# A two-layer recurrent trunk with mixture-of-experts layers: column-group sums for the query and key norms, norms and head rows spread by transfers, coefficients spread in 2 KB runs, another order of the first chunk's products, and the shared down weights loaded ahead of routing

## The chip, the cores and the metric

The kernel is one program on one core of a Trainium2 chip. TensorE (PE) multiplies matrices out of SBUF into PSUM, VectorE (DVE), ScalarE (ACT) and GpSimd (POOL) work element by element, and SyncE (SP) issues most transfers to a set of 16 DMA engines. The metric is the device time of one execution in microseconds; lower is better.

## The reference

The input is x, 256 tokens of 1024 float32 channels, with 16 meta tokens put before it: T = 272 tokens. Two layers follow, each a mixer and a mixture of experts, each with its residual and layer norm.

- Layer 0's mixer projects h by one matrix of 6160 columns. It has two halves. One is a gated linear recurrence over positions. The other is a gated delta rule with 8 heads of 128: queries and keys go through a causal convolution of width 4, SiLU and a norm, `t * rsqrt(sum(t * t) + eps)` over the 128 channels of a head; keys are scaled by a per-token, per-head beta; decays g are summed along each chunk of tokens; inside a chunk a unit lower triangular system of `kb @ k.T * decay` is solved; and a state of 128x128 per head is carried over the chunks. Both halves go through one output projection.
- Layer 1's mixer is a diagonal complex state space model of 64 groups (S5), whose input coefficients are worked out from its parameters on the chip.
- The mixture of experts: 64 experts of width 256, 8 for each token, chosen by a sigmoid router with group limits, and one shared expert that all tokens use. All 64 experts' weights, 3 MB each, are read in each layer.

## The kernel before

Activations stand transposed, channels on partitions and the 272 tokens along the free dimension. A float32 matmul is two passes of TensorE and two records in the trace. The program is a row of blocks, and all engines meet at the end of each block.

**in_projection** (0 to 207 us in the trace). TensorE goes through 48 tiles of 128 output columns (`IN_ORDER`), 8 matmuls of 128x128 by 272 columns each (L371). Tiles 0 to 31 are in turn a key or query tile and a tile that is only copied, tiles 32 to 47 values and the recurrence's input. SP loads the 512 KB of a tile's weights into a ring of 8 slots: `load(n)` waits until tile n-8 is done (L302). ACT starts the convolution of each key, query, value or input tile from its PSUM bank and DVE adds three taps (L541, L543); tile n uses the bank of the tile four places before it, so TensorE waits for DVE if that is far behind.

For each of the 16 key and query tiles ACT squares it (L447), TensorE sums the squares over partitions by one matmul with a 128x128 matrix of ones (L386), which leaves the sum on every partition, ACT takes the root (L455), and DVE inverts it (L559) and multiplies (L560). After eight of the later tiles (`spread_at`) TensorE spreads one head's row of decays G and of beta over 128 partitions, with a one-hot matrix `sel8` (L398, L399); ACT copies the decays to `gb` and DVE multiplies keys by beta into `kb_o` (L555). Beside it POOL works out the S5 weights. For those, SP stores a table of coefficients to DRAM (L331) and loads it back in eight transfers, each spread over 16 partitions in runs of 64 floats (L337). At the end SP loads `lru_w`, 2 MB, once tile 43 is done (L341). Then TensorE computes the first three gates of the recurrence (L228), which need it.

**group_mixers** (207 to 345 us): the other gates, decay matrices, then a list of 32 work items `(level, set)` for the triangular inverses. Item i is `off_times_x(i)` (L732 to L742) and, one item later, `products(i)` (L758, L765), small matmuls of 64x64 and 16x16, with an ACT copy and DVE subtractions between. Level 0 is items 0 to 4, the joining level items 28 to 31. The products of the first chunk of 16 tokens are put among the items:

```
early = {22: new_values, 25: state, 28: outputs}
for i in range(len(work)):
    off_times_x(i)
    for half in range(2):
        if i - half in early:
            early[i - half](half)
    if i >= 1:
        products(i - 1)
solve_rhs(2)
products(len(work) - 1)
solve_rhs(3)
```

After them come `project(0, 0)` (L850), the two large chunks and the rest of the output projection. SP loads the first experts' weights when the sixth `outputs` is done.

**norm_and_route** and the expert loop, once in each layer. In norm_and_route TensorE, ACT and DVE work out the routing, POOL stores the rows and asks for the first two gathers. In layer 0 SP loads the shared expert's down weights (1 MB) first, waits for the first gather to be asked, then for `ordered`, and loads an expert. In layer 1 it waits until the first gather has landed, then for `ordered`, loads the expert and then the shared down weights (L1287). In the expert loop the weights of 64 experts stream through six slots, while TensorE does gate and up (L1895), down (L1950) and the way back to the tokens.

## Time and profile before

| | us |
|---|---|
| median of 3 runs | 1526.09 |
| lowest, highest | 1524.43, 1526.24 |
| the profiled execution | 1527.0 |
| its span | 1525.2 |
| TensorE busy in the span | 1439.5 (94%) |
| VectorE busy | 648.8 (43%) |
| mean granted TensorE clock | 0.98 |

The span is the time from the first instruction to the last on the core; 1.8 us of the execution lie around it. A busy share is an average over stages. The granted clock is a share of 2.4 GHz: 1.00 is 2.4 and 0.50 is 1.2. The DMA share is the mean busy share of the 16 DMA engines.

### The profile page before, as it was taken

The page shows a single profiled execution, that of the slowest core. Times are in us where ns is not written, and L with a number is a line of the kernel's source. Part 1 is how long each engine was busy: PE and PEld are TensorE (multiplying, and loading weights), DVE is VectorE, ACT ScalarE, POOL GpSimd, SP SyncE. Part 2 cuts the span into 40 slices and gives each one's busy share as a digit, 9 for nine tenths or more (in the row PEclk, how much of TensorE's full clock was granted, in tenths as well). Part 3 has the DMA queues.
Part 4 walks back from the last instruction along what each step waited for, and adds up shares of the span by engine and source line. Part 5 has one row for each costly group of instructions (what it writes and reads, how often), then busy time and mean ns, then how long its engine had stood idle before and what let it go on. Part 6 is the DMA issues. An engine that isn't in the chain of part 4 may idle for free. (4 is left out here: it accounts for less than half of the span.)

```text
span 1525.2 us, 24355 instructions
## 1 busy us (share of the span) xinstructions
PE 1439.5 (94%) x9430; PEld 847.1 (56%) x9430; DVE 648.8 (43%) x1463; ACT 338.3 (22%) x714; POOL 250.3 (16%) x331
## 2 busy tenths in 40 slices
PE   8999998999899899999998999988989999999986
PEld 6888768887555455454453467863434444434422
DVE  2767558632532344344342358063233333333324
ACT  3755454320410111111111030141001111111111
POOL 5779625301100000000000000011000000000000
PEclk9999999899999999999999999999999999999999
DMA  8669462049599999999999984849999999999996
GB/s 286 212 197 229 167 179 76 2 171 383 214 417 425 423 422 425 420 419 418 416 425 422 412 319 154 359 184 371 418 424 424 425 424 422 418 423 421 426 419 249
DMA packets 98832, 512.38 MB, mean 336 GB/s; under 512 B 36996, under 2 KB 38084, under 8 KB 59804
## 3 DMA queue, kind: packets, MB, share of 16 engines
q1 hardware_dynamic: 88892, 481.75, 79.7%
q0 software_dynamic: 9824, 29.05, 5.0%
q8 instruction: 78, 1.28, 0.3%
q14 instruction: 38, 0.31, 0.1%
HBM read 508.85 MB, written 17.10 MB: 345 GB/s over the span
## 5 line engine op out<-in xcount | busy, mean ns | idle before, releaser
L1895 PE MATMUL banks<-upper,e_xgT 128*64 128x512 f32 (+1 forms) x880 | 193.7, 606 | 7.3 <-issue 6.5
L371 PE MATMUL banks<-hT,dense_ring 128*128 128x272 f32 x768 | 183.9, 398 | 5.2 <-DMA dense_ring<-in_w_in 5.2
L1467 POOL DMA_INDIRECT x_xg<-rows_dram,x_idx x54 | 53.5, 991 | 803.5 <-DVE x_idx L1459 781.7
L2108 DVE TENSOR_TENSOR e_ac<-e_sl,banks 128x256 f32<-128x256 f32 x54 | 22.7, 421 | 371.7 <-ACT e_sl L2024 371.7
L1895 PE MATMUL banks<-experts,e_xgT 128*64 128x512 f32 (+1 forms) x720 | 172.6, 611 | 5.7 <-issue 5.4
L371 PEld LDWEIGHTS banks<-hT,dense_ring 128*128 128x128 f32 x768 | 146.7, 192 | 38.6 <-DMA dense_ring<-in_w_in 5.2
L1895 PEld LDWEIGHTS banks<-upper,e_xgT 128*64 128x64 f32 (+1 forms) x880 | 65.1, 130 | 126.9 <-issue 126.9
L1895 PE MATMUL banks<-dense_ring,e_xgT 128*64 128x512 f32 (+1 forms) x288 | 126.8, 593 | 0.0
L2024 ACT ACTIVATE e_sl<-banks 128x256 f32<-128x256 f32 x54 | 20.8, 385 | 472.5 <-PE banks L1895 472.5
L1950 PE MATMUL banks<-dense_ring,e_aT 128*64 128x512 f32 (+1 forms) x304 | 113.3, 611 | 3.4 <-DVE acc L2078 2.8
L1915 PE MATMUL banks<-x_sg,route_consts 128*128 128x272 f32 x432 | 104.3, 393 | 0.5 <-DVE acc L2093 0.5
L1895 PEld LDWEIGHTS banks<-experts,e_xgT 128*64 128x64 f32 (+1 forms) x720 | 55.9, 130 | 86.2 <-issue 86.2
L2122 DVE COPY route_consts<-banks 128x512 f32<-128x512 f32 x54 | 37.4, 692 | 149.0 <-PE banks L1950 149.0
L1950 PE MATMUL banks<-experts,e_aT 128*64 128x512 f32 (+1 forms) x360 | 89.7, 602 | 11.0 <-DMA dense_ring<-in_moe_down 5.9
L1950 PE MATMUL banks<-upper,e_aT 128*64 128x512 f32 (+1 forms) x360 | 91.4, 624 | 8.8 <-DMA dense_ring<-in_moe_down 6.8
L1913 PE MATMUL banks<-route_consts,x_sg 128*128 128x512 f32 x216 | 97.5, 594 | 0.8 <-DVE acc L2090 0.8
L2073 DVE TENSOR_TENSOR acc<-acc,banks 128x272 f32<-128x272 f32 x208 | 89.8, 438 | 9.5 <-PE banks L1915 6.4
L1915 PEld LDWEIGHTS banks<-x_sg,route_consts 128*128 128x128 f32 x432 | 80.0, 190 | 17.4 <-issue 1.7
L2078 DVE TENSOR_TENSOR acc<-acc,banks 128x512 f32<-128x512 f32 x100 | 68.8, 688 | 25.8 <-PE banks L1913 23.3
L1872 PEld LDWEIGHTS banks<-ident,x_xg 128*128 128x128 f32 x432 | 46.2, 141 | 47.5 <-issue 47.5
L1895 PE MATMUL banks<-x_gate_up,e_xgT 128*64 128x512 f32 (+1 forms) x160 | 70.5, 593 | 2.0 <-DMA experts<-in_moe_gate_up 1.8
L541 DVE SCALAR_TENSOR_TENSOR upper<-banks,conv_w,upper 128x271 f32<-128x271 f32 x64 | 31.9, 498 | 75.3 <-ACT upper L431 61.7
(462 smaller groups left out, 2067.6 us busy)
## 6 DMA issues: line engine op xcount, KB each, us to landing
upper<-in_moe_gate_up SPq DMA_DIRECT2D x43, 2048.0 KB, 22.2
experts<-in_moe_gate_up SPq DMA_DIRECT2D x34, 2048.0 KB, 21.7
upper<-in_moe_down SPq DMA_DIRECT2D x43, 1024.0 KB, 17.9
experts<-in_moe_down SPq DMA_DIRECT2D x43, 1024.0 KB, 17.4
dense_ring<-in_moe_down SPq DMA_DIRECT2D x38, 1024.0 KB, 19.4
dense_ring<-in_moe_gate_up SPq DMA_DIRECT2D x18, 2048.0 KB, 21.8
upper<-in_moe_gate_up SPq DMA_DIRECT2D x24, 1024.0 KB, 18.0
dense_ring<-in_w_in SPq DMA_DIRECT2D x47, 512.0 KB, 4.8
```

Source lines behind the costliest of these rows:

```text
L371: mm = pe.matmul(ps[g % 4][:, 0:T], slot[:, n % SLOTS_IN, c, :], hT[:, c, :], start=(c == 0), stop=(c == DC - 1))
L541: step.done(dve.scalar_tensor_tensor(out=dst[:, j:], in0=src[:, 0:T - j], scalar=w(j), in1=dst[:, j:], op0=ALU.mult, op1=ALU.add))
L1467: pool.indirect_dma_start(out=ex["xg"][:, i % 2, :], out_offset=None, in_=mem["rows_dram"], in_offset=bass.IndirectOffsetOnAxis(ap=ex["idx ...
L1872: mm = pe.transpose((t0b, t1b)[c // 4][:, (c % 4) * P:(c % 4 + 1) * P], xg[:, i % 2, c * P:(c + 1) * P], ident[:])
L1895: mm = pe.matmul(gub[e * n:(e + 1) * n, :], xgT[:, i % 2, c, e * n:(e + 1) * n], gate_up_weights(mem, j)[:, c, :], start=(c == 0), stop=(c ...
L1913: pe.matmul(cb[m][:], sg[:, i % 4, tokens], ys[:, columns], start=True, stop=True).then_inc(cmm, 1)
L1915: pe.matmul(cb[m % 4][:, 0:W], ys[:, m * P:(m + 1) * P], sg[:, i % 4, :], start=True, stop=True).then_inc(cmm, 1)
L1950: mm = pe.matmul(yb[e * n:(e + 1) * n, :], aT[:, f, e * n:(e + 1) * n], down_weights(mem, j)[:, f, h * BLOCK:(h + 1) * BLOCK], start=(f == ...
L2073: dve.tensor_tensor(acc[:, m, 0:W], acc[:, m, 0:W], cb[m % 4][:, 0:W], ALU.add).then_inc(addd, 1)
L2078: dve.tensor_tensor(total[:, tile, columns], total[:, tile, columns], cb[m][:], ALU.add).then_inc(addd, 1)
L2108: dve.tensor_tensor(ac[:], sl[:], gub[:, FF:], ALU.mult).then_inc(mul, 1)
L2122: dve.tensor_copy(ys[:, BLOCK:], y1b[:]).then_inc(ye1, 1)
```

## The change

In in_projection the squares of four tiles are kept, and four matmuls with 32 columns of ones put their sums into the four 32-row groups of one PSUM bank, after tiles 9, 17, 25 and 33. One root on ACT and one reciprocal on DVE serve four tiles. SP stores rows 0, 32, 64 and 96 of the result to DRAM and loads them back spread over 128 partitions, 544 KB, into a half of `kb_o` or `gb`, and DVE multiplies four tiles at once, at tiles 16, 22, 38 and 42. The head rows of beta and decays go to DRAM and back too, 1088 KB each; DVE multiplies four heads by beta at tiles 40 and 44. `sel8` and its load are gone. The S5 coefficients are stored in two transfers and come back in runs of 2 KB. In group_mixers four matmuls of 384 columns, whose result nothing reads, are put before items 1 to 4, and the first chunk's products get other places. In layer 1's norm_and_route the shared down weights are the first load, and SP waits for two gathers to be asked in place of one landed.

```diff
+                def spread_rows(dst, rows):
+                    n = rows.shape[0]
+                    return sp.dma_start(dst.rearrange("p h t -> p (h t)"),
+                                        rows.rearrange("h t -> (h t)").unsqueeze(0).broadcast_to([P, n * T]))
+                def store_norms(g):
+                    sp.wait_ge(inverted, g + 1)
+                    sp.dma_start(k["norms_dram"][g], root[0:P:QUAD]).then_inc(rows_out, 16)
+                def spread_norms(g):
+                    sp.wait_ge(rows_out, norms_out[g])
+                    if g > 0:
+                        sp.wait_ge(rows_in, norms_in[g] - 16)
+                    spread_rows(norms[g], k["norms_dram"][g]).then_inc(rows_in, 16)
...
                     if n == 30:
                         sp.wait_ge(moved, 2)
-                        sp.dma_start(k["s5_cf_dram"].rearrange("b a x m -> a b (x m)"),
-                                     cf_rows.rearrange("j x m -> j (x m)")).then_inc(kept, 16)
+                        for g in range(2):
+                            sp.dma_start(k["s5_cf_dram"][g],
+                                         cf_rows[:, :, STATES * g:STATES * (g + 1)]).then_inc(kept, 16)
                     if n == 32:
...
                         for i in range(8):
-                            src = k["s5_cf_dram"].rearrange("b a x (g s) -> b g (a x) s", g=2)[i // 2, i % 2]
-                            sp.dma_start(smem["s5_wide"][16 * i:16 * i + 16].rearrange("p a x s -> p (a x) s"),
-                                         src.unsqueeze(0).broadcast_to([16, DC * 2 * STEP, STATES])).then_inc(spread, 16)
+                            src = k["s5_cf_dram"][i % 2].rearrange("(a b) x s -> b a (x s)", b=4)[i // 2]
+                            sp.dma_start(smem["s5_wide"][16 * i:16 * i + 16].rearrange("p a x s -> p a (x s)"),
+                                         src.unsqueeze(0).broadcast_to([16, DC, 2 * STEP * STATES])).then_inc(spread, 16)
+                    if n >= 20 and n % 8 == 4:
+                        store_norms(n // 8 - 2)
+                    if n >= 20 and n % 8 == 5:
+                        spread_norms(n // 8 - 2)
+                    if n == 30:
+                        sp.wait_ge(decayed, 1)
+                        sp.wait_ge(decay_exp, 4)
+                        sp.dma_start(k["heads_dram"][0], beta).then_inc(rows_out, 16)
+                        sp.dma_start(k["heads_dram"][1], G).then_inc(rows_out, 16)
+                    if n == 31:
+                        sp.wait_ge(rows_out, heads_out)
+                        sp.wait_ge(normed, 2)
+                        spread_rows(kb_o, k["heads_dram"][0]).then_inc(rows_in, 16)
+
+                sp.wait_ge(normed, 4)
+                spread_rows(gb, k["heads_dram"][1]).then_inc(rows_in, 16)
                 sp.wait_ge(proj_done, place(N - 5) + 1)
                 sp.dma_start(ring[:, 0], k["lru_w"]).then_inc(mem["lru_w_ready"], 16)
...
-                    if n % 2 == 1 and 3 <= n < 35:
-                        i = n // 2 - 1
-                        pe.wait_ge(squared, i + 1)
-                        if i >= 2:
-                            pe.wait_ge(rooted, i - 1)
-                        pe.matmul(sums[i % 2][:, 0:T], ones[:], sq[:, i % 2, :], start=True, stop=True).then_inc(summed, 1)
-                    if n in spread_at:
...
-                        pe.matmul(to_g[:, 0:T], sel8[decay_rows, h, :], G, start=True, stop=True).then_inc(s_bc, 1)
-                        pe.matmul(to_beta[:, 0:T], sel8[0:HEADS, h, :], beta, start=True, stop=True).then_inc(s_bc, 1)
+                    if n in (9, 17, 25, 33):
+                        g = n // 8 - 1
+                        pe.wait_ge(squared, 4 * (g + 1))
+                        if g >= 2:
+                            pe.wait_ge(rooted, g - 1)
+                        for b in range(4):
+                            mm = pe.matmul(sums[g % 2][QUAD * b:QUAD * (b + 1), 0:T], ones[:, 0:QUAD], sq[:, b, :],
+                                           start=True, stop=True)
+                        mm.then_inc(summed, 1)
...
+                norms_at = (16, 22, 38, 42)
...
+                    if n in (10, 18, 26, 34):
+                        g = n // 8 - 1
+                        dve.wait_ge(rooted, g + 1)
+                        dve.reciprocal(root[:], root[:]).then_inc(inverted, 1)
+                    if n in norms_at:
+                        g = norms_at.index(n)
+                        dve.wait_ge(rows_in, norms_in[g])
+                        normal = qkv[:, 4 * g:4 * g + 4, :]
+                        dve.tensor_tensor(normal, normal, norms[g], ALU.mult).then_inc(normed, 1)
+                    if n in (40, 44):
+                        half = slice(n - 40, n - 36)
+                        dve.wait_ge(normed, 2)
+                        dve.wait_ge(rows_in, beta_in)
+                        dve.tensor_tensor(kb_o[:, half], kb_o[:, half], keys[:, half], ALU.mult)
+                dve.wait_ge(rows_in, decays_in)
...
-                early = {22: new_values, 25: state, 28: outputs}
+                hold_at = range(1, 5)
+                held = offmask[:].rearrange("p l t -> p (l t)")
+                early = {22: (new_values, 0), 23: (new_values, 1), 25: (state, 0), 27: (state, 1), 30: (solve_rhs, 2),
+                         31: (outputs, 0)}
                 for i in range(len(work)):
+                    if i in hold_at:
+                        pe.matmul(bank[2][:, 0:LEVELS * HALF], ident[:], held, start=True, stop=True)
                     off_times_x(i)
-                    for half in range(2):
-                        if i - half in early:
-                            early[i - half](half)
+                    if i in early:
+                        step_of_rest, which = early[i]
+                        step_of_rest(which)
                     if i >= 1:
                         products(i - 1)
-                solve_rhs(2)
+                solve_rhs(3)
                 products(len(work) - 1)
-                solve_rhs(3)
+                outputs(1)
...
-                    if i in (26, 27):
-                        state_in(i - 26)
+                    if i in (26, 28):
+                        state_in((i - 26) // 2)
...
             def _(sp):
-                if layer == 0:
-                    load_shared_down(sp, k, mem, layer)
-                    sp.wait_ge(asked, 1)
-                else:
-                    sp.wait_ge(ex["gathered"][0], 16)
+                load_shared_down(sp, k, mem, layer)
+                sp.wait_ge(asked, layer + 1)
                 sp.wait_ge(ordered, 1)
                 load_expert(sp, k, mem, layer, FIXED)
-                if layer > 0:
-                    load_shared_down(sp, k, mem, layer)
```

## Rows read from the trace of the kernel before

**Rows 1.** The page's head, busy time of the engines, all DMA packets.
```profile
span 1525.2 us, 24355 instructions
...
PE 1439.5 (94%) x9430; PEld 847.1 (56%) x9430; DVE 648.8 (43%) x1463; ACT 338.3 (22%) x714; POOL 250.3 (16%) x331
...
DMA packets 98832, 512.38 MB, mean 336 GB/s; under 512 B 36996, under 2 KB 38084, under 8 KB 59804
```

**Rows 2.** Windows of in_projection: stretch, length, busy of each engine, clock, DMA share, GB/s.
```profile
160.00:180.00 20.00, 20.00 (x90) 15.11 (x89) 9.36 (x19) 5.13 (x11) 18.50 (x16) 1.00 0.40 133
180.00:200.00 20.00, 20.00 (x91) 14.59 (x89) 7.74 (x18) 11.41 (x23) 0.99 (x2) 1.00 0.35 132
```

**Rows 3.** Groups of instructions, 0 to 206 us: busy us, mean ns, idle before.
```profile
L559 DVE RECIPROCAL qk_norms<-qk_norms 128x272 f32<-128x272 f32 x16 | 29.6, 1848 | 0.3
...
L386 PE MATMUL banks<-qk_squares,ones 128*128 128x272 f32 x32 | 10.1, 396 | 0.5 <-ACT qk_squares L447 0.5
...
L398 PE MATMUL banks<-beta_G,sel 8*128 8x272 f32 x16 | 5.8, 440 | 0.0
```

**Rows 4.** Timeline of TensorE in in_projection: start, us, records.
```profile
66.70 7.50 PE L371 MATMUL banks<-hT,dense_ring 128*128 128x272 f32 x32
74.04 0.62 PE L386 MATMUL banks<-qk_squares,ones 128*128 128x272 f32 x2
74.50 3.83 PE L371 MATMUL banks<-hT,dense_ring 128*128 128x272 f32 x16
...
169.30 0.49 PE L398 MATMUL banks<-beta_G,sel 8*128 8x272 f32 x1
...
169.96 3.93 PE L371 MATMUL banks<-hT,dense_ring 128*128 128x272 f32 x16
173.82 0.49 PE L398 MATMUL banks<-beta_G,sel 8*128 8x272 f32 x1
```

**Rows 5.** Timeline of TensorE in layer 0's expert loop.
```profile
435.22 7.07 PE L1895 MATMUL banks<-upper,e_xgT 128*32 128x512 f32 x64
```

**Rows 6.** DMA issues, 100 to 215 us: count, KB each, median us to landing.
```profile
upper<-s_cf_dram SPq DMA_DIRECT2D x8, 256.0 KB, 12.1
...
dense_ring<-in_lru_w SPq DMA_DIRECT2D x1, 2048.0 KB, 7.7
```

**Rows 7.** Timeline of SP's issues, 160 to 206 us.
```profile
186.63 0.33 SPq L341 DMA_DIRECT2D dense_ring<-in_lru_w  x1
```

**Rows 8.** Windows of group_mixers, at level 0 and at the joining level.
```profile
239.00:242.50 3.50, 1.82 (x48) 1.47 (x43) 3.47 (x7) 1.20 (x4) 2.74 (x4) 1.00 0.03 7
242.50:249.50 7.00, 5.35 (x97) 5.22 (x98) 4.25 (x10) 4.32 (x10) 5.04 (x7) 0.51 0.01 2
283.50:287.00 3.50, 3.50 (x58) 2.87 (x53) 2.17 (x6) 0.81 (x3) 0.10 (x1) 0.99 0.02 5
287.00:297.00 10.00, 10.00 (x70) 8.91 (x69) 5.74 (x12) 4.10 (x20) 0.76 (x1) 0.50 0.01 2
```

**Rows 9.** Timeline of TensorE, level 1 of the inverses.
```profile
246.16 1.09 PE L765 MATMUL banks<-route_consts,Y_near 64*64 64x64 f32 x16
247.01 1.09 PE L765 MATMUL banks<-Y_near,route_consts 64*64 64x64 f32 x16
...
249.96 0.64 PE L742 MATMUL banks<-upper,route_consts 64*64 64x64 f32 x16
250.43 0.64 PE L765 MATMUL banks<-route_consts,Y_near 64*64 64x64 f32 x16
```

**Rows 10.** Windows of both expert loops and of layer 1's routing.
```profile
1005.00:1020.00 15.00, 12.54 (x68) 8.48 (x67) 10.42 (x29) 9.76 (x20) 2.98 (x2) 1.00 0.03 14
...
1140.00:1450.00 310.00, 305.46 (x1380) 127.66 (x1378) 109.01 (x225) 41.88 (x95) 17.73 (x18) 0.99 1.01 423
...
400.00:880.00 480.00, 460.11 (x2402) 231.60 (x2404) 174.91 (x429) 59.39 (x135) 25.65 (x26) 0.98 1.01 418
```

**Rows 11.** Timeline of SP's issues after layer 1's routing.
```profile
1034.92 0.53 SPq L1287 DMA_DIRECT2D dense_ring<-in_sh_down  x1
```

More of the change, by code:

```diff
@@ L263, in in_projection @@
         beta, G, c8, eps = mem["beta_G"][0:HEADS], mem["beta_G"][decay_rows], mem["c8"], mem["eps"]
[L264 to L265 removed]
+        logit, keys, gb, kb_o = bd[decay_rows], qkv[:, 0:DC, :], mem["gb"], mem["kb_o"]
+        norms = (kb_o[:, 0:4], kb_o[:, 4:8], gb[:, 0:4], gb[:, 4:8])
+        decayed, rows_out, rows_in = sem("decays_done"), sem("head_rows_stored"), sem("head_rows_spread")
         squared, summed, rooted, normed = sem("qk_squared"), sem("qk_summed"), sem("qk_rooted"), sem("qk_normed")
+        inverted = sem("qk_inverted")
+        norms_out, norms_in = (16, 32, 80, 96), (16, 32, 64, 80)
+        heads_out, beta_in, decays_in = 64, 48, 96
         decay_in, decay_exp, act_step = sem("decay_in"), sem("decay_exp"), sem("inproj_act_step")
@@ L294, in in_projection @@
         cf_ps = mem["psum"][:, 6:8]
-        row_ps = ((cf_ps[:, 0], cf_ps[:, 1]), sums)
         slot = ring[:].rearrange("p i c n -> p (i c n)").rearrange("p (s c n) -> p s c n", s=SLOTS_IN, c=DC)
@@ L318, in _ @@
                     load(n)
-                for name in ("ident", "ident2", "offmask", "causal", "sel8", "lru_b", "lru_lam", "head_par", "norm_w",
+                for name in ("ident", "ident2", "offmask", "causal", "lru_b", "lru_lam", "head_par", "norm_w",
                              "ln_par", "eps"):
@@ L444, in _ @@
                         act.wait_ge(silu_done, i + 1)
-                        if i >= 2:
-                            act.wait_ge(summed, i - 1)
-                        act.activation(sq[:, i % 2, :], qkv[:, i, :], ACT.Square).then_inc(squared, 1)
-                    if n % 2 == 0 and 4 <= n < 36:
-                        i = n // 2 - 2
-                        act.wait_ge(summed, i + 1)
-                        if i >= 2:
-                            act.wait_ge(normed, i - 1)
-                        q = i // DC
-                        act.activation(nrm[:, i % 2, :], sums[i % 2][:, 0:T], ACT.Sqrt, scale=float(P) if q else 1.0,
+                        if i >= 4:
+                            act.wait_ge(summed, i // 4)
+                        act.activation(sq[:, i % 4, :], qkv[:, i, :], ACT.Square).then_inc(squared, 1)
+                    if n in (10, 18, 26, 34):
+                        g = n // 8 - 1
+                        act.wait_ge(summed, g + 1)
+                        if g > 0:
+                            act.wait_ge(rows_out, norms_out[g - 1])
+                        q = g // 2
+                        act.activation(root[:], sums[g % 2][:, 0:T], ACT.Sqrt, scale=float(P) if q else 1.0,
                                        bias=eps[:, q:q + 1]).then_inc(rooted, 1)
@@ L2957, in constants @@
         offmask[:, lv, :] = (row // (2 * b) == col // (2 * b)) & (row // b % 2 == 0) & (col // b % 2 == 1)
-    sel8 = np.zeros((BD_ROWS, HEADS, P), f)
-    for h in range(HEADS):
-        sel8[h, h, :] = 1.0
-        sel8[DECAY_ROW + h, h, :] = 1.0
     ex = np.arange(E)
@@ L3055 @@
     k["rows_dram"] = nc.dram_tensor("rows_dram", (T, D), F32, kind="Internal").ap()
-    for name, shape in (("s5_table_dram", (P, S5_TILES, 2, STEPS)), ("s5_cf_dram", (4, DC, 2 * STEP, P)),
+    for name, shape in (("s5_table_dram", (P, S5_TILES, 2, STEPS)), ("s5_cf_dram", (2, S5_TILES, 2 * STEP, STATES)),
+                        ("norms_dram", (4, 4, T)), ("heads_dram", (2, HEADS, T)),
                         ("s5_cb_dram", (P, S5_TILES, 2, QUAD)), ("s5_cw_dram", (STEP, P, S5_TILES, 2, QUAD)),
```

51 lines of the change are left out of this document (13 added, 38 removed).

## The prediction

> **What bounds the kernel now.** I read the page first: TensorE is busy 94% of the span, and 512 MB move at a mean of 336 GB/s [rows 1], so both are near a limit, though not everywhere the same one. The windows then give the bound stage by stage. In in_projection TensorE is busy 20.00 of 20.00 us in every window from 20 us to 200 us, the DMA engines at 0.32 to 0.40 late in it, VectorE and ScalarE with time over, and GpSimd is finished soon after 180 us, more than 20 us before the block ends at 207 [rows 2]. So a matmul that goes there is worth its full time. In both expert loops the DMA share is 1.01 at 418 and 423 GB/s [rows 10]: those loops last as long as their weights take. TensorE's savings inside them buy nothing, but each begins at an event of the stage before, so time gained ahead of a loop moves its whole stream. The reader is to see three kinds of stretch: bound by TensorE (in_projection), bound by TensorE at a clock that falls twice in group_mixers [rows 8], and bound by the stream.
>
> **Norm sums and head rows.** The timeline gives the pace: two tiles from 66.70 to 74.04 are 3.67 each; the ones matmul that follows takes to 74.50, 0.46 [rows 4]. Sixteen of those go: 7.4. The one wait for squares, 0.5, goes too [rows 3]. A head's pair of one-hot matmuls has its first records at the same time and takes 0.66 (169.30 to 169.96), and the tile after it takes 3.86 instead of 3.67 (169.96 to 173.82) [rows 4]: 0.85 a head, eight heads 6.8. Removed: 14.7.
>
> Added are four groups of four matmuls with 32 columns of weights. Can four column groups stream at once? In layer 0's loop 64 records of 128*32 with 512 columns take 7.07 us [rows 5], 0.11 each, where 272 columns at full width take 3.67/16 = 0.23: scaled to 512 columns, 0.43, four times 0.11. So yes, and a group's two passes are 0.46. The array changes its shape before and after, which the head pair pays too: its two passes are 0.46 and it costs 0.85 [rows 4]. I take 0.85, the nearest row, so 3.4 for four. The ends are 0.46 each, 1.8, and all four one after another, 4 x 0.46 + 0.4 = 2.2 each, 9.0. Net of this part: -11.3, from -12.9 to -5.7.
>
> What hides the rest. VectorE loses 12 reciprocals of 1.85 us [rows 3], ScalarE 12 roots; neither bounds TensorE. The new round trips are on SP and DMA. SP stores group g when it comes to load tile 20, 28, 36, 44, that is when tile 12, 20, 28, 36 is done, three tiles after the group's sums, so it does not stand there. The tightest is the second: its spread is issued when tile 21 is done and VectorE asks at tile 22. Behind that wait stand VectorE's taps of tile 24, whose bank TensorE needs for tile 28. So TensorE has tiles 22 to 27, 6 x 3.67 = 22 us, and the longest landing of this kind of spread in the trace is 12.1 [rows 6]. SP also waits for those norms before it spreads beta at tile 31's load, with eight slots of weights ahead: hidden. The spread of decays stands in SP's queue ahead of `lru_w`. That load was issued at 186.63 [rows 7] and took 7.7 [rows 6]; TensorE asks for it after four more tiles, 14.7. At the same rate, 2048 KB in 7.7, the 1088 KB before it take 4.1: 11.8 to 12.5 with the issues, so 2 us are left. If the spread took 12.1 [rows 6], `lru_w` would come at 19.8, and TensorE would stand 5.1.
>
> **Coefficients in 2 KB runs.** Of the 36996 packets under 512 bytes [rows 1] 8192 go, and 1024 of 2 KB come for them. The weights' loads behind them never held TensorE [rows 2], and GpSimd has 20 us to spare, and still about 9 when the block ends 11 earlier. Cost and gain 0. If the cover were gone, the landing of 12.1 is the most that it could give.
>
> **The held clock and the first chunk's products.** Between 242.5 and 249.5 the clock is 0.51, after a stretch in which TensorE was busy 1.82 of 3.50, waiting for VectorE [rows 8]. The four new matmuls stand in those gaps: 384 columns, 2 x 0.32 = 0.65 each by the pace above, 2.6 in all, and 1.68 of 3.50 was idle with more after it, since item 5 waits for VectorE whatever TensorE does. Cost 0, at most 2.6. At full clock, the five groups from 246.16 to 249.96 take 0.47 each instead of 3.80 together [rows 9]: 1.45. Half of the busy time, 5.35, is the top: 2.7. I take -1.5.
>
> The second fall, 287 to 297, is dearer: TensorE is busy 10.00 of 10.00 at 0.50 [rows 8], so the same work at 2.4 GHz takes 5.0. It was busy all of the 3.50 us before as well. What filled those was both `outputs` of the first chunk, 16 rows by 16, and small products. The change moves one behind item 31 and one behind the loop, puts `solve_rhs(2)`, which uses all rows and columns, between the joining items, and takes `state(1)` one item further from `state(0)`. Nothing in that stretch then stands as close together as the two `outputs` did. I take the clock as held: -5.0, with 0 as the other end. The work is the same, and `solve_rhs(2)` needs item 26 and the first state, both there by item 30. What is late next is the ScalarE roots of `outputs(1)`, but `project(0, 0)` and two `new_values` cover them.
>
> The Trainium skill (TensorE: Matmul & The Clock Gate, HAM oscillation) speaks against this part: it asks only that TensorE have no long idle gap, and by that the order of matmuls changes nothing. The trace disagrees for before, as the clock fell with no idle time ahead of it [rows 8]. By the rule the sum would be 5.0 higher.
>
> **Down weights.** In layer 1 they are issued at 1034.92 [rows 11], at the head of the saturated stream; after the change when the block starts, where the DMA share is 0.03 over 15 us [rows 10]. 1.05 MB at 423 GB/s is 2.5, and every later landing comes that much earlier. The other wait is no dearer: `ordered` comes after both gathers are asked. -2.5, or 0 if the stream is not what ends the loop.
>
> **Sum.** 11.3 + 1.5 + 5.0 + 2.5 = 20.3. The profiled execution took 1527.0, 1.8 around its span; 1506.7. The median of the runs is 0.9 lower, so 1505.8.
>
> **Rivals.** (A) The clock falls again around the joining level, by the amount of small matmuls that is left there. For it: items 28 to 31 themselves are small, and they ran at 0.50 without lifting it. Against: the full-array work now among them. 1505.8 + 5.0 = 1510.8. This is the case that the skill's rule above gives. (B) The column groups stream one by one or drain longer: up to 5.6 more, 1511.4; rows 5 speaks against. (C) The decays' spread delays `lru_w`: 5.1 more, 1510.9; one DRAM row read 128 times is not in the trace. (D) The down weights' move gives nothing: 1508.3; the saturated windows speak against. (E) Time gained ahead of the loops is swallowed by their streams, and only the 2.5 stay: 1523.6. Against: the first load waits for the sixth `outputs`, which moves along. (F) The other side: the same spread of decays takes so long that its stall eats all. TensorE stands from 14.7 us after tile 43; `lru_w` adds 7.7; so it decides when the spread takes over 14.7 - 7.7 + 20.3 = 27.3 us, and gives over 1529 beyond 30.5. That is 2.5 times the longest landing in the trace.
>
> **How the numbers follow.** Forecast 0.55, A 0.22, B 0.05, C 0.08, D 0.04, E 0.03, F 0.03. The time is the forecast's, 1505.8. The low end takes the group sums at 1.8 instead of 3.4 (-1.6), the first fall at 2.7 (-1.2) and 1.8 for the spread of the three runs: 1501. The high end takes A, B or C with a little on top: 1512. E, F and pairs of A to C are left out, under 2 in 10. No change can be told from one within 0.2%, 3 us. A to D and the forecast are faster, E just at the border: faster 0.94, same 0.03, slower 0.03.
>
> **What would show it.** The block of in_projection should end near 195.5 instead of 207, with no idle time of TensorE in it. Records of 128*32 after tiles 9, 17, 25 and 33 should start four at a time. The clock should be 1.00 from 230 to 330. SP's down load should stand before the gathers in layer 1. The prediction is wrong if TensorE waits for `lru_w` or for a bank, if the clock falls at the joining level, or if the loops begin earlier but do not end earlier.

## The result and the profile after

The changed kernel takes 1514.3 us, the median of 5 runs (1511.21 to 1516.94), and the kernel before took 1526.09 beside it (5 runs, 1524.12 to 1529.1): a ratio of 0.9924, 95% interval 0.9909 to 0.9938. That is 11.8 us less where I had forecast 20.3, and 2.3 us over the top of my range. The profiled execution took 1514.3 as well, 12.7 less than the one of before. Run again in another series the same kernel took 1512.12 (6 runs, 1509.06 to 1513.33), a ratio of 0.9907 (0.9888 to 0.9927).

The page of the changed kernel, head, busy engines and packets, against [rows 1]:

```profile
span 1512.4 us, 24220 instructions
...
PE 1427.0 (94%) x9406; PEld 834.3 (55%) x9406; DVE 623.5 (41%) x1433; ACT 299.5 (20%) x670; POOL 250.8 (17%) x331
...
DMA packets 93045, 516.70 MB, mean 342 GB/s; under 512 B 29458, under 2 KB 30578, under 8 KB 53762
```

7538 packets under 512 bytes went, of the 8192 that I had counted for the coefficients. In_projection, in three views of the changed kernel: the timeline of TensorE around a group of sums (start, us, records), the windows against [rows 2] (length, busy of PE, weight loads, DVE, ACT, POOL, then clock, DMA share, GB/s), and the groups against [rows 3]:

```profile
75.69 3.83 PE L404 MATMUL banks<-hT,dense_ring 128*128 128x272 f32 x16
79.45 0.67 PE L420 MATMUL banks<-qk_squares,ones 128*32 128x272 f32 x8
```

```profile
160.00:180.00 20.00, 20.00 (x89) 16.59 (x88) 12.62 (x20) 9.53 (x17) 18.58 (x15) 1.00 0.40 128
180.00:195.00 15.00, 14.66 (x64) 11.80 (x63) 7.18 (x13) 5.03 (x10) 1.49 (x2) 1.00 0.54 218
```

```profile
L575 DVE RECIPROCAL qk_roots<-qk_roots 128x272 f32<-128x272 f32 x4 | 7.4, 1852 | 1.5 <-ACT qk_roots L477 1.5
...
L420 PE MATMUL banks<-qk_squares,ones 128*32 128x272 f32 x32 | 2.7, 405 | 0.2 <-ACT qk_squares L469 0.2
```

A group of four sums starts eight records at once and holds TensorE for 0.60 us, from 79.45 to the next tile at 80.05; that tile's second record starts 0.34 after its first, where the later ones follow at 0.23, so a group costs 0.70. The block ends at 195.1 instead of 207.0. Group_mixers, windows of TensorE alone, against [rows 8]; what ran at the fallen clock in the kernel before runs in these two stretches, 12 us and more earlier:

```profile
230.00:242.00 12.00, 10.96 (x310) 1.00 0.02 4
...
270.00:290.00 20.00, 19.78 (x205) 1.00 0.01 2
```

The clock is 1.00 throughout. The first projection starts at 278.5 instead of 295.3, and layer 0's routing at 358.6 instead of 376.2: 17.6 us gained, of 17.8 forecast. So far the times are those that I had written. The loss is in layer 1's mixer, behind layer 0's expert loop. Its near terms are small matmuls (32 columns of weights), 128 records early and 128 late, with the layer norm's 16 sums between them. First the kernel before, then the changed one, timelines of TensorE (the value in brackets is the idle time before the records, and what ended it; "issue" is idle time for which the profile shows no reason):

```profile
897.13 1.46 PE L2599 MATMUL banks<-s_cw,dense_ring 128*32 128x32 f32 x128
898.52 3.70 PE L2717 MATMUL banks<-acc,ident 128*128 128x512 f32 x8
```

```profile
876.35 4.26 PE L1350 MATMUL banks<-s_ln_sq,ones 128*128 128x272 f32 x16
880.77 1.27 PE L2626 MATMUL banks<-s_cw,dense_ring 128*32 128x32 f32 x127 [0.17 <-issue]
886.94 0.21 PE L2626 MATMUL banks<-s_cw,dense_ring 128*32 128x32 f32 x1 [4.90 <-issue]
887.08 6.05 PE L2744 MATMUL banks<-acc,ident 128*128 128x512 f32 x8
```

The kernel before goes through its 128 late near terms (L2599, now L2626) in one row. The changed one does 127, stands for 4.90 us, and does the last. Then its eight turning records (L2717, now L2744) take 6.05 us instead of 3.70, at a fallen clock:

```profile
880.00:887.00 7.00, 1.93 (x131) 0.86 1.04 407
887.00:894.00 7.00, 7.00 (x38) 0.65 1.00 412
```

The kernel before has a fall of its own 20 us further on, 0.54 between 911 and 918, so part of this is only moved. From the late near terms to layer 1's routing the changed kernel takes 115.6 us (880.8 to 996.4) and the one before 111.0 (897.1 to 1008.1): 4.6 lost. The gain at layer 1's routing is 11.7, and at the end 12.7. The late near terms themselves start 16.3 earlier, 1.3 less than the routing's gain; the repeat shows that this varies (there they start 18.3 earlier). Over all the profiles the time from layer 0's routing to the late near terms is 518.5 to 523.0 us.

### The profile page after: what moved, and what is told of

Read it like the earlier page. It is cut to its first block and busy times, and to the rows that moved or that the text cites. A ratio compares the mean times of both kernels' runs of the same rounds, so it can differ in the third digit from the quotient of the medians.

```text
span 1512.4 us, 24220 instructions
## 1 busy us (share of the span) xinstructions
PE 1427.0 (94%) x9406; PEld 834.3 (55%) x9406; DVE 623.5 (41%) x1433; ACT 299.5 (20%) x670; POOL 250.8 (17%) x331
## 3 DMA queue, kind: packets, MB, share of 16 engines
q8 instruction: 77, 1.26, 0.3%
HBM read 513.15 MB, written 17.14 MB: 351 GB/s over the span
## 5 line engine op out<-in xcount | busy, mean ns | idle before, releaser
L404 PE MATMUL banks<-hT,dense_ring 128*128 128x272 f32 x768 | 179.7, 396 | 5.4 <-DMA dense_ring<-in_w_in 4.9
## 6 DMA issues: line engine op xcount, KB each, us to landing
upper<-in_moe_down SPq DMA_DIRECT2D x43, 1024.0 KB, 17.8
```

What stands on the lines that cost most here:

```text
L404: mm = pe.matmul(ps[g % 4][:, 0:T], slot[:, n % SLOTS_IN, c, :], hT[:, c, :], start=(c == 0), stop=(c == DC - 1))
```

## The experiments

All are built from the changed kernel, but for one that is built from the kernel before. Ratios are to the kernel before, run beside each. Line numbers move by 1 to 4 with each edit.

**1. The same kernel again.** No edit.

> The changed kernel unchanged. It ran at 1514.3, and its profile has TensorE standing 4.9 us at the last of the 128 near terms at the end of layer 0's expert loop, a stall that the kernel before doesn't have, and the clock at 0.65 to 0.83 for 13 us after it. Theory 1 (the stall belongs to this program: its instructions come late to TensorE there) expects it again at the same record, 4 to 6 us, and a time of 1512 to 1516. Theory 2 (a wait on data or on a transfer that the profile attributes badly) expects the same here. Theory 3 (one execution was disturbed) expects no idle time there, and the wait gone from the list, at about the same median.

1512.12, ratio 0.9907. Its timeline of TensorE:

```profile
878.84 1.28 PE L2626 MATMUL banks<-s_cw,dense_ring 128*32 128x32 f32 x127
884.84 0.21 PE L2626 MATMUL banks<-s_cw,dense_ring 128*32 128x32 f32 x1 [4.72 <-issue]
```

The stall stands at the same record. It belongs to the program and not to one execution: theory 3 (one execution was disturbed) falls.

**2. 32 small matmuls in idle time at the start.**

```diff
+for _ in range(32):
+    pe.matmul(mem["bank"][6][0:QUAD, 0:8], ones[:, 0:QUAD], ones[:, 0:8], start=True, stop=True)
 for n in range(N):
     if n == 4:
         pe.wait_ge(loaded, 48)
```

> 32 matmuls of 8 columns on constants are added at TensorE's start, in the 4.9 us in which it waits for its first operands; nothing else changes, so that each later instruction of TensorE stands 32 further on in its program. Theory 1 (late instructions, at a place given by the position in the program) expects the stall to leave the last of the near terms: it shows elsewhere, or falls where it is hidden; then the clock holds at 1.00 after the loop, inputs of layer 1's mixer begin 7 us earlier, and the time is 1506 to 1509. Theory 2 (data or a transfer) and theory 4 (the DMA queues' contention sets it, wherever the instructions stand) expect the same 4.9 us at the same record and 1513 to 1516.

1509.51 (six runs: 1502.20, 1502.66, 1508.91, 1510.11, 1511.34, 1512.22), ratio 0.9889 (0.9865 to 0.9913). In the profiled execution, which took 1502.2, the stall is gone:

```profile
877.31 1.30 PE L2628 MATMUL banks<-s_cw,dense_ring 128*32 128x32 f32 x128
878.53 3.70 PE L2746 MATMUL banks<-acc,ident 128*128 128x512 f32 x8
```

From the late near terms to the routing it takes 108.9 us (877.3 to 986.2). 64 records that compute nothing, 870 us earlier, take away a stall of 4.9 us. Neither a wait on data (theory 2) nor contention that hits this place whatever instructions stand there (theory 4) expects that: what counts is how many instructions stand ahead. But the median moved less than that one profile promises; the runs of this kernel lie in two groups, and I come back to that.

**3. The first chunk's products in their old places, and no held matmuls.** `early`, `solve_rhs` and `state_in` as before the change, and without the two lines

```diff
-if i in hold_at:
-    pe.matmul(bank[2][:, 0:LEVELS * HALF], ident[:], held, start=True, stop=True)
```

> The four held matmuls are left out and the first chunk's products stand where they stood before the change; all the rest is the changed kernel. My theory of this part: the clock falls twice again, as in the kernel before, near 242 to 250 and 287 to 297, each by half, and the first projection begins 6 to 7 us later than in the changed kernel: 6.5 us more in all if nothing later takes it up, 1520 to 1521. Rival (the skill-free one: the falls hung on when this work started or on what ran beside it, not on its order): clock 1.00 there and the same 1514. TensorE also has 4 instructions less, so the stall after layer 0's loop may move, which would show in its place and is counted apart.

1513.46, ratio 0.9916 (0.9897 to 0.9936): a miss of 7. Windows of TensorE:

```profile
232.00:236.00 4.00, 2.90 (x55) 0.50 0.00 0
...
268.00:272.00 4.00, 4.00 (x82) 1.00 0.00 0
272.00:276.00 4.00, 4.00 (x60) 0.88 0.00 0
276.00:280.00 4.00, 4.00 (x41) 0.50 0.02 4
```

Both falls are back, the second after TensorE had been busy all of the time, so the order of the products is what held the clock there (experiment 8 takes the two parts of the edit apart). Layer 0's routing begins at 364.1 instead of the repeat's 358.4, 5.7 later, and layer 1's at 998.0 instead of 993.2, 4.8 later. The medians are only 1.3 apart, within both intervals: at the end of the kernel the worth of the held clock cannot be told from nothing. Part of it is given back in layer 1's mixer, where the stall has changed place and is short:

```profile
878.23 0.70 PE L2627 MATMUL banks<-dense_ring 128*32 128x96 f32 x24 [0.44 <-PEq L1829]
879.31 2.35 PE L2627 MATMUL banks<-dense_ring 128*32 128x96 f32 x104 [0.37 <-issue]
...
886.68 3.27 PE L2742 MATMUL banks<-acc,ident 128*128 128x512 f32 x7
891.79 0.59 PE L2742 MATMUL banks<-acc,ident 128*128 128x512 f32 x1 [1.84 <-issue]
```

TensorE has 8 records less ahead of it (9398 on the page, not 9406), and the stall stands 8 records further on: one late near term, then seven turning records. The other stall, 0.37 behind the 24th early near term, is 104 + 16 + 128 + 7 = 255 records back, twice 128 within one. So there is a boundary every 128 records or, as each of these records has its weight load, every 256 instructions.

**4. Layer 1's shared down weights behind the first expert again.**

```diff
-load_shared_down(sp, k, mem, layer)
+if layer == 0:
+    load_shared_down(sp, k, mem, layer)
 sp.wait_ge(asked, layer + 1)
 sp.wait_ge(ordered, 1)
 load_expert(sp, k, mem, layer, FIXED)
+if layer > 0:
+    load_shared_down(sp, k, mem, layer)
```

> Layer 1's shared down weights are asked for behind the first expert's loads again, as before the change; the wait for the gathers' asking stays. If their 1.05 MB ahead of the stream are worth what the stream's rate says, the end comes 2.5 us later than the changed kernel's: ratio 1.0017. If they are worth what the two profiles show (the loop's share of the gain grew by 1.1), 1.1 later: 1.0007. If the stream isn't what ends the loop, 0.

1514.49 against 1512.12 for the repeat in the same series: 2.4 later. In the two profiles layer 1's routing begins at 993.1 and 993.2, and the executions take 1513.2 and 1511.1: 2.1. SP's queue in each, the repeat first:

```profile
993.20 0.33 SPq L1319 DMA_DIRECT2D dense_ring<-in_sh_down  x1
1016.48 0.34 SPq L1277 DMA_DIRECT2D x_gate_up<-in_moe_gate_up  x1
```

```profile
1017.46 0.35 SPq L1296 DMA_DIRECT2D dense_ring<-in_moe_down  x1
1017.85 0.58 SPq L1319 DMA_DIRECT2D dense_ring<-in_sh_down  x1
```

That is near what the stream's rate says for 1.05 MB, 2.5. But the two intervals overlap, and two profiles alone do not settle it either: from layer 1's routing to the end the kernel before takes 517.1, and the changed kernel 516.0 in both of its profiles, only 1.1 less. Over all fourteen profiles this stretch is 513.9 to 517.5 in the eleven with the early load, 515.6 in the mean, and 517.1, 517.2 and 518.3 in the three with the late one: 1.9 less, with a spread of nearly 4.

**5. The kernel before, with 52 small matmuls.** The edit of the second experiment, with 52.

> The kernel before, with 52 matmuls of 8 columns on constants added at TensorE's start, in the idle time before its first operands; nothing else. Counted from the first run's records: the stall stands between near terms 127 and 128 in the changed kernel, between the 7th and 8th of the eight turning records in the old order (8 records fewer ahead of it), and is gone with 64 records more; it recurs every 128 records. The kernel before has 24 records more than the changed one ahead of this place, so its boundary lies near near term 103, and 104 more records bring one to near term 127. Theory 1 (instructions come late at a boundary of 128 records when the 128 before it ran in 1.3 us and the DMA engines are full) expects a stall of 2 to 5 us within a few records of the last of the near terms, as in the changed kernel, in a kernel that never had it, and a time 2 to 6 us over that of before: ratio 1.001 to 1.004. The rival (something in the change itself, a wait or a transfer it moved, makes the stall) expects none and a ratio of 1.000.

1531.89 (7 runs, 1531.06 to 1534.0), ratio 1.0046 (1.0026 to 1.0065): slower, by 6.9 us.

```profile
896.41 2.56 PE L1320 MATMUL banks<-s_ln_sq,ones 128*128 128x272 f32 x10 [2.33 <-issue]
898.90 1.20 PE L2601 MATMUL banks<-s_cw,dense_ring 128*32 128x32 f32 x117
902.98 0.42 PE L2601 MATMUL banks<-s_cw,dense_ring 128*32 128x32 f32 x11 [2.88 <-issue]
```

The stall came into a kernel that had none over 0.2 us at its late near terms, 11 records from the end of the near terms, with another of 2.33 just 127 records ahead of it (10 + 117): 5.2 in all. Nothing of the change's code is in this kernel. So the change makes the stall only by moving a boundary to the worst place. My count was 10 records off: I had said near term 127 and it is 117, and in the kernel before the boundary is at near term 93 (117 + 104 - 128), not 103; its trace has an idle time of 0.15 just there. The change took 24 records out and moved the boundary by 34. That instructions without a record, such as waits, make up the other 10 is not shown. The time was more than I expected too, 6.9 against 2 to 6; the profiled executions differ by 4.1, and 2.2 of it lies between the late near terms and layer 1's routing.

**6. 40 small matmuls.**

> The changed kernel with 40 such matmuls in place of 32: the boundaries move by 16 more records, to near term 47, with the one before at the 95th of the early near terms and the next at the 39th of inputs. By the durations in the trace the 128 records on its two sides take 6.2 and 6.3 us, where 32 matmuls gave 6.0 and 6.7, and a supply takes 6.2 (from the boundary at 878.6 to the record at 884.8 in the repeat). Theory 1 expects no stall over 0.3 us and more runs at 1502 to 1505 than with 32, where two of six were there: a median of 1503 to 1508. If the low runs have another cause than the supply, the median stays at 1509 to 1511.

1507.63 (1505.15 to 1514.39), ratio 0.9890 (0.9864 to 0.9916).

```profile
874.36 1.53 PE L2631 MATMUL banks<-dense_ring 128*32 128x96 f32 x64 [0.18 <-issue]
...
879.68 0.61 PE L2628 MATMUL banks<-s_cw,dense_ring 128*32 128x32 f32 x47
881.73 0.90 PE L2628 MATMUL banks<-s_cw,dense_ring 128*32 128x32 f32 x81 [1.43 <-issue]
...
888.09 1.11 PE L2711 MATMUL banks<-hT,s_wb 32*128 32x68 f32 x25 [0.40 <-issue]
```

The boundaries lie where counted, at near term 47 and at the 39th record of inputs; the one before them lies at the 64th early near term, where my 95 was a slip in the sum. The length was a miss: 1.43 us of stall, since this supply took 7.4 us (874.36 to 881.73), not 6.2. The median lies in my range of 1503 to 1508 all the same, which is luck, as I gave that range for no stall.

**7. The late near terms in four parts.** `s5_near_terms` takes the tiles to do, and the layer norm's sums call a function after each.

```diff
-norm["tensor"](pe)
-s5_near_terms(pe, mem, late=True)
-for _ in range(4):
+part = lambda i: s5_near_terms(pe, mem, True, range(2 * i, 2 * i + 2))
+norm["tensor"](pe, lambda c: part(c - DC + 2) if c >= DC - 2 else None)
+for i in range(4):
     pe.matmul(mem["bank"][3], mem["ident"][:], yT_all, start=True, stop=True)
+    if i < 2:
+        part(i + 2)
```

> The changed kernel with the late near terms of layer 1's mixer in four parts of 32 records, behind the last two sums of squares and behind the first two turning matmuls, in place of one run of 128 records in 1.3 us. The boundary that stalled now falls in the last of the four parts, five records from its end, and the 128 records before it take 3.7 us by the trace in place of 1.3. Theory 1 expects the stall at that record, shorter by the 2.4: 2 to 3 us, and 1509 to 1512. If the stall were a wait for data or had a fixed length, it would be 4.9 again, or gone altogether.

1509.37 (1505.39 to 1514.39), ratio 0.9902 (0.9877 to 0.9928).

```profile
879.64 0.46 PE L2628 MATMUL banks<-s_cw,dense_ring 128*32 128x32 f32 x31 [0.39 <-issue]
...
883.57 0.44 PE L2628 MATMUL banks<-s_cw,dense_ring 128*32 128x32 f32 x26
885.87 0.26 PE L2628 MATMUL banks<-s_cw,dense_ring 128*32 128x32 f32 x6 [1.86 <-issue]
```

The same boundary, 6 records from the end where I had said 5, with 1.86 us of stall: the supply from 879.64 to 885.87 is 6.2 us as ever, and TensorE now has more to do in that time. The stall is the supply's time less the time that the 128 records take. The median is within the interval of the changed kernel's.

**8. Only the held matmuls left out.** The two lines of the third experiment.

> Only the four held matmuls are left out; the first chunk's products keep their new places. If the held matmuls are what keeps the clock up near 235 to 242 and the places what keeps it up near 280, the windows show the first fall again (0.5 to 0.7 over some 7 us) and not the second, and the first projection begins 1 to 2 us later than in the changed kernel. Rival: either part alone brings both, so that the clock stays at 1.00 everywhere. TensorE has 8 records less, so the stall of the instruction supply should stand between the 7th and 8th turning record, as in the old order. Time within 2 us of the changed kernel's.

1512.65, ratio 0.9915 (0.9892 to 0.9937). Windows of TensorE:

```profile
230.00:242.00 12.00, 9.73 (x233) 0.72 0.00 1
270.00:290.00 20.00, 19.78 (x219) 1.00 0.01 2
```

The first fall is back and the second is not, so each part holds its own. From the last tile of in_projection to layer 0's routing it takes 168.6 us (191.9 to 360.5), against 167.1 in the changed kernel (191.5 to 358.6) and 172.6 in the third experiment (191.5 to 364.1): the held matmuls are worth 1.5 and the places 4.0 at this point of the program. In the medians neither shows (1512.65 here). The stall after the seventh turning record is there (1.76), and at the two boundaries before it TensorE stands for 1.03 and 0.70.

**9. A quiet stretch.** In `load_s5`, behind the first MB of cw:

```diff
+sp.wait_ge(s5["near_ready"], 1)
 sp.dma_start(halves(s5["wb"][:], 0), halves(k["s5_wb_dram"], 0)).then_inc(s5["wb_low"], 16)
```

> The changed kernel, but all loads of layer 1's mixer behind the first MB wait until the late near terms are done, so that the DMA engines are nearly idle while these run; the boundaries stay where they are. In group_mixers, where the DMA share is 0.02, 128 records pass in 3.7 us with no idle time, so there a supply takes 3.7 us or less, against 6.2 to 7.4 in the runs with full DMA engines. Theory 1 (the supply queues behind the loads) expects the stall of 4.7 to 4.9 us at near term 127 to shrink to 2.4 us or less; TensorE then waits some 4 to 8 us for the first half of wb instead, which is issued late on purpose, so the time is no better than the changed kernel's: 1510 to 1518. The rival (the supply takes 6.2 us whatever the DMA engines do) expects the 4.7 to 4.9 us again, and then the wait for wb on top.

1513.16 in its one run.

```profile
883.14 0.19 PE L2627 MATMUL banks<-s_cw,dense_ring 128*32 128x32 f32 x1 [2.11 <-issue]
...
891.90 2.25 PE L2710 MATMUL banks<-hT,s_wb 32*128 32x68 f32 x64 [3.25 <-DMA s_wb<-s_wb_dram]
```

At the same record the stall is 2.11 instead of 4.9, with the DMA share at 0.08 from 880 to 885. The boundary is crossed at the last record of the layer norm's sums, at 879.5 (878.6 in the repeat), so the supply takes 3.6 us here and 6.2 in the repeat: the loads account for the rest. The late loads cost 3.25 in their place.

**10. Only the later loads held.** The same wait, put behind the first halves of wb and turns.

> The changed kernel, but only the loads that are needed later (three parts of cw, the second halves of wb and turns, 6.1 MB of 9.2) wait until the late near terms are done. At some 420 GB/s the 4.1 MB left last 10 us from 873, so the DMA engines are still full when the supply of near term 127's boundary runs, but with a shorter queue. If the supply waits for what is queued ahead on its engines, the stall shrinks to 1 to 3 us, and the time is 1508 to 1511; if it shares each engine's time evenly with whatever is active, it stays near 4.7 and 1512 to 1514. The held loads are in time by my sum: issued at about 882 to 885, 6.1 MB take 15 us, and the far parts, first, land by 893, 12 us ahead of their first use.

1512.88 (1511.74 to 1515.98), ratio 0.9916 (0.9891 to 0.9941), with the stall at 4.90 as in the changed kernel. The DMA share was still 0.95 from 880 to 885: with the engines full at that moment, a shorter queue of loads made no difference.

**11. Both: the later loads held, and 32 small matmuls.**

> The loads held as in the run before and the 32 small matmuls at TensorE's start together: a candidate for a version that beats both kernels. With 32 the stall was absent from the profiled run and the six runs were 1502 to 1512. Expected: no stall over 0.3 us near the late near terms, and a median of 1503 to 1507; if the spread of that kernel's runs has another source, 1509 again.

1506.31 (1504.43 to 1513.57), ratio 0.9873 (0.9844 to 0.9902), with no idle time at the near terms. The profiled execution took 1511.06 even so: it reached the late near terms at 882.0, later than any of the changed kernel's, and took 112.5 from there to layer 1's routing. This is the lowest median of all. Against the changed kernel's repeat, each by its own runs of before, it is 0.9966; with both intervals taken together that is from 0.993 to 1.000, so that it is faster than the changed kernel is likely and not settled. It is faster than the kernel before by 1.3%.

**12. The coefficients in 256 B runs again.** The store and the eight spreads as before the change.

> The changed kernel with the coefficients stored and spread in 256 B runs again, as before the change. My prediction put this edit at 0, since neither GpSimd nor the weights behind it hold TensorE in in_projection. Expected: in_projection ends at the same time within 0.2 us, the landings of these eight transfers near 12 instead of 11.3 us, and a ratio to the changed kernel of 1.000 within 0.001. Rival: the loads behind it on SP's queue come late once the block is 12 us shorter, and TensorE stands for a slot of weights, up to some us.

1515.21 (1511.47 to 1516.51), ratio 0.9919 (0.9891 to 0.9946). The rival came true in the trace; the medians, 3.1 apart with overlapping intervals of the ratio, do not settle it. SP's queue and TensorE in this kernel:

```profile
106.47 22.70 SPq L354 DMA_DIRECT2D upper<-s_cf_dram  x8
```

```profile
139.25 3.93 PE L403 MATMUL banks<-hT,dense_ring 128*128 128x272 f32 x16 [3.06 <-DMA dense_ring<-in_w_in]
```

SP's queue in the changed kernel, and then in the kernel before:

```profile
106.41 5.28 SPq L355 DMA_DIRECT2D upper<-s_cf_dram  x8
```

```profile
110.77 17.14 SPq L337 DMA_DIRECT2D upper<-s_cf_dram  x8
```

To issue the eight spreads held SP for 22.70 us, against 5.28 with runs of 2 KB, and the weights issued behind them came 3.06 us late.

## Why the prediction was wrong

- **In_projection, -11.3: right.** It is -11.9 (207.0 to 195.1). A group of sums costs 0.70 with the slower start of the tile behind it, between the 0.46 and the 0.85 that I weighed, so the four cost 2.8 and not 3.4: 14.7 - 2.8 = 11.9. Rival B, column groups one by one, is out. The spread of the decays was issued at 177.11 and `lru_w` behind it landed after 11.9 us; TensorE did not wait for it, so C and F are out. Both were priced by 12.1 as the longest landing of the old spreads [rows 6]; that is the median of the eight, and the longest is 12.3, which changes neither.
- **Coefficients, 0: right in the sum by luck, for a reason that did not hold.** I wrote that the loads behind them never held TensorE. That was so before, where issuing them took 17.14 us of SP's time; in the changed kernel the old runs hold TensorE for 3.1 (experiment 12). Whether the norms' stores or the shorter block does it was not taken apart. I had looked at the time to landing and not at the issuing engine. The edit gains nothing by itself and saves what the others would have lost.
- **The two falls of the clock, -1.5 and -5.0: right at layer 0's routing, the second a little large.** Measured 1.5 and 4.0 there; at the end of the kernel the medians of the third experiment and the repeat are 1.3 apart and do not show it. Rival A is out. The Trainium skill (TensorE: Matmul & The Clock Gate, HAM oscillation), by which only long idle gaps matter, is not borne out: the third experiment puts the old order back, and the clock falls to 0.50 behind 8 us in which TensorE was busy 4.00 of 4.00.
- **Down weights, -2.5: a little large.** 2.1 and 2.4 by the fourth experiment, 1.1 by the kernel before against the changed one, 1.9 over all profiles; D (nothing) is unlikely by these. E is out: 12.7 stay at the end, not 2.5.
- **What failed is the sum itself.** I subtracted all of 11.3 + 1.5 + 5.0 + 2.5 from 1527.0, which puts any change in the rest of the program at nothing, and gave no reason. Of the ways for that to fail, I priced only the streams of the two loops (E) and named no rival in layer 1's mixer, which no edit touches. Layer 0's routing begins 17.6 earlier, and layer 1's only 11.7 (the repeat: 17.8 and 14.9). Its stall of 4.7 to 4.9 us, 4.6 net in one profile and 3.4 in the repeat, is the largest part of the 8.5 us missed. The terms themselves were off by less: the second fall by 1.0 and the down weights by some 0.3 too high, in_projection by 0.6 too low. With the first profile's 4.6 that gives 1505.8 + 4.6 + 1.0 + 0.3 - 0.6 = 1511.1, where the first series measured 1514.3; with the repeat's 3.4 it gives 1509.9, where the repeat measured 1512.1. The 2 to 3 us that are left are within what executions of one kernel differ by, and I assign them to nothing.

The mechanism is shown in five steps: the stall repeats at the same record (1), moves by as many records as are added or taken (2, 3, 6, 8), comes into the kernel before when it is moved there (5), shrinks when the same records take longer (7), and shrinks when the DMA engines are idle (9). Instructions reach TensorE in blocks of 128 such records; the next block comes 6.2 to 7.4 us after a boundary in the stalls with full DMA engines, 3.6 when they are nearly idle; and 128 near terms run in 1.3. The profile lists the transfers that bring them:

```profile
q8 instruction: 77, 1.26, 0.3%
```

The page only sums these up, but the trace has the start and the end of each packet, and they tie the transfers to the stalls. Packets of this queue come through the whole kernel, one for some 122 records of TensorE in the mean; instructions without a record may be what is short of 128, which is not shown. Where TensorE stands, it goes on 1.2 to 1.4 us after the end of one (us from the span's start; the boundary is the moment at which TensorE entered the block that it then ran through, for (1) and (9) at the last of the norm's sums):

| kernel | boundary | packet starts | packet ends | TensorE goes on | idle |
|---|---|---|---|---|---|
| changed | 880.77 | 884.50 | 885.60 | 886.94 | 4.90 |
| the same again (1) | 878.6 | 882.29 | 883.42 | 884.84 | 4.72 |
| old order (3) | 879.31 | 883.05 | 883.98 | no wait | 0 |
| before, with 52 (5) | 896.41 | 900.66 | 901.62 | 902.98 | 2.88 |
| with 40 (6) | 874.36 | 878.84 | 880.34 | 881.73 | 1.43 |
| four parts (7) | 879.64 | 883.46 | 884.56 | 885.87 | 1.86 |
| quiet (9) | 879.5 | 880.80 | 881.76 | 883.14 | 2.11 |

The packet itself takes about as long in the quiet stretch (0.96) as among the loads (0.9 to 1.5). What differs is the time before it starts: 3.7 to 4.5 us after the boundary with full DMA engines, about 1.3 in the quiet stretch. So what is slow is the wait for the instructions' transfer to begin. In the kernel before, the boundary ahead was passed at 892.4, the packet started 3.0 us later and ended at 896.64, and near term 94 ran at 898.08, after an idle time of 0.15: the same chain, almost in time. What the transfer waits for among the loads is not shown.

1.26 MB in 77 packets is 16 KB each. The Trainium skill (Runtime: NRT & Kernel Launch, Instruction fetch mechanics) says that instructions come in blocks of 16 KiB, 256 of them, over a queue of their own, and that a crossing is "mostly hidden". The count agrees with the runs here; that it is hidden holds for most of this trace, and does not where 128 records take less than 6 us and the DMA share is about 1.0.

**What stays open.** The kernels without the full stall have wider runs (1502 to 1512 with 32 small matmuls, 1505 to 1514 with 40) than the changed kernel in the repeat's series (1509 to 1513), though not much wider than it has over both of its series (1509 to 1517), and their medians gain 3 to 6 us where one profile gained 9. Of those 9 only 5.5 lie in layer 1's mixer (108.9 against 114.4 in the repeat); the two loops give 2.0 and 1.9, and no edit explains these. Without the stall the mixer takes 108.9 in one profile (2) and 112.5 in another (11), so what the stall costs net is known to some 3 us only. Each profile shows one or two falls of the clock between 880 and 920, at different places. What parts the runs was not tried.

## What to carry to other kernels

When a change adds or takes instructions on an engine, look for stretches further on where that engine goes through very many very short instructions while the transfers are saturated: a boundary of its instruction supply may move into them or out of them. An unexplained "issue" wait there is tested in one run, by adding a few dozen idle instructions at the start, and by looking in the trace for an instruction packet that ends just before the engine goes on. Mixing the short instructions with long ones shortened the stall here, from 4.9 to 1.9 us, though no gain in the whole time could be told. And a transfer is priced by the time that its issue holds the queue as well as by its landing: the cover that hides it may be taken away by the rest of the same change.

## What the runs showed of the hardware

- 52 matmuls of 8 columns at the start made the kernel before 6.9 us slower (ratio 1.0046, 1.0026 to 1.0065); 5.2 us of idle time came in 890 us later.
- In layer 1's mixer the supply of TensorE's instructions took 6.2 to 7.4 us for 128 records with their weight loads while the DMA share was about 1.0, and 3.6 us at 0.08. The difference is in the time until the 16 KB packet starts (3.7 to 4.5 us against about 1.3), not in the packet (about 1 us), and TensorE goes on 1.2 to 1.4 us after its end.
- Four matmuls of 32 columns of weights and 272 columns, on the array's four column groups, with two passes each, hold TensorE for 0.60 us in all and slow the next tile's start by 0.10, where one full-width matmul of two passes holds it for 0.46 [rows 4].
- Eight transfers of 256 KB, each read 16 times, kept SP 17 to 23 us in issuing them with runs of 256 B, and 5.3 us with runs of 2 KB.
- One held matmul of full width at each of four items kept the clock at 1.00 through a stretch in which it otherwise fell to 0.50 for 7 us; one exchange of 16-row products with larger ones did the same for 10 us, without any idle time in it.
